# Split probabilities and values in a two-layer encoder kernel, and an output projection by row tile

## What was changed

The probabilities are copied by ACT to PH (fp32r, high part), and DVE writes the rest to PL; both have one buffer, in the place of PT's two. The values of an iteration are split once, by ACT (`v_high`) and DVE, into 128 columns, high beside low. For each key tile `output` issues two one-pass products, PH and PL against the same 128 columns. Partitions 0 to 63 of bank 5 then hold the high values' part, 64 to 127 the low values'. ACT copies the lower half to the result's place (`out_half`), DVE adds the upper one. In C the products of a sample head go by key tile over the query tiles in reach; the first covers all four, with zeros written once.

```diff
@@ ACT, attend
+                    if u >= 2 and br.units[u - 2][3]:
+                        out_half(l, br, it, u - 2)
                     act.wait_ge(p_turn.sem, p_turn.at(l, u0 + u))
...
-                        act.wait_ge(pv_mm.sem, pv_mm.at(l, br.hs0 + it * (2 * br.heads) + br.hs(u) - 2))
+                        act.wait_ge(pv_mm.sem, pv_mm.at(l, br.hs0 + it * (2 * br.heads) + br.hs(u) - 1))
...
-                    act.activation(PT[:, br.hs(u) % 2, k0:k0 + n, (t - t0) * P:(t - t0 + 1) * P],
+                    act.activation(PH[:, k0:k0 + n, (t - t0) * P:(t - t0 + 1) * P],
...
+            def out_half(l, br, it, u):
...
+                act.wait_ge(pv_mm.sem, pv_mm.at(l, br.hs0 + it * (2 * br.heads) + br.hs(u)))
+                if br.name != "X":
+                    act.wait_ge(o_out.sem, o_out.at(l, it * (br.heads // 2) + (br.pair0 + h // 2) - 1))
+                act.activation(o_of(br, h, s), bank[5][HD:P, 0:SEQS[s][1] * P], ACT.Copy).then_inc(o_half.sem, 1)
@@ DVE, attend
+                def low(u):
...
+                    dve.wait_ge(p_ev.sem, p_ev.at(l, u0 + u))
+                    dve.tensor_tensor(PL[:, k0:k0 + n, c], bank[3 + u % 2][:, 0:n * P].rearrange("p (k n) -> p k n", k=n),
+                                      PH[:, k0:k0 + n, c], ALU.subtract).then_inc(p_lo.sem, 1)
...
                     if u + ahead < nu:
                         maxima(u + ahead)
+                    if u:
+                        low(u - 1)
...
-                    if last and h % 2:
+                    if last:
                         due.append(u)
@@ PE, attend
-                    pe.wait_ge(p_ev.sem, p_ev.at(l, u0 + u))
...
+                    pe.wait_ge(p_lo.sem, p_lo.at(l, u0 + u))
...
+                    pe.wait_ge(v_lo.sem, v_lo.at(l, v_index(br, it)))
+                    pe.wait_ge(o_ev.sem, o_ev.at(l, n - 1))
...
+                        if br.name == "C" and nk == 4:
+                            q0, q1 = ((0, 4), (0, 3), (1, 4), (2, 4))[k]
+                            q0, q1 = q0 * P, q1 * P
+                        pe.matmul(bank[5][:, q0:q1], v_of(br, h, s, k), PH[:, k, q0:q1], start=k == 0, stop=False)
+                        ins = pe.matmul(bank[5][:, q0:q1], v_of(br, h, s, k), PL[:, k, q0:q1], start=False, stop=k == nk - 1)
...
-                    turn(u)
                     for v in due:
                         output(v)
+                    turn(u)
@@ SP: A and B's stores, C's stores, first branch load, expert loads
-                        store_gate(l, g, i)
                         if i == 0 and g % 2:
                             store_pair(l, g - 1)
+                        store_gate(l, g, i)
...
-                    if c % 3 == 2:
-                        store_pair(l, 8 + c // 3 * 2)
                     for i in range(4):
+                        if c % 3 == 1 and i == 2:
+                            store_pair(l, 8 + c // 3 * 2)
                         store_gate(l, 8 + c, i)
...
-                load_branch(0, fg_mm, 4 * NGATE - 1)
+                load_branch(0, lo_made, NGEMM - 1)
```

```diff
@@ PE
+                for i in range(NT):
+                    project(2 * i, 0, 4)
+                    if i == NSAMPLE + 1:
+                        turn_affinities(1)
+                    project(2 * i, 4, KD)
+                    if i >= 1:
+                        turn_h(i - 1)
+                    project(2 * i + 1, 0, 4)
+                    if i >= 1:
+                        route(i - 1)
+                    project(2 * i + 1, 4, KD)
+                turn_h(NT - 1)
+                route(NT - 1)
+                turn_affinities(0)
@@ DVE
+                for i in range(NT):
+                    if i >= 1:
+                        norm2(i - 1)
+                    if i == NSAMPLE + 1:
+                        affinities_in(1)
+                        best8(1, 0)
+                    residual(2 * i)
+                    if i == NSAMPLE + 1:
+                        for r in range(1, 4):
+                            best8(1, r)
+                    if i >= 1:
+                        affinity(i - 1)
+                    residual(2 * i + 1)
+                best8(1, 4)
+                norm2(NT - 1)
+                for r in range(5, 7):
+                    best8(1, r)
+                affinity(NT - 1)
+                best8(1, 7)
+                affinities_in(0)
+                for r in range(CAPS[0] // 8):
+                    best8(0, r)
```

More of the change, by code:

```diff
@@ L327, in build @@
         take = arena()
-        take("before_KC", [P, 4, NT, 256])
-        KC = take("KC", [P, NT, 256])
+        take("before_KC", [P, (4 * 256 + QR + KVR + ROPE) * NT])
+        KC = [take("KC0", [P, NT, P]), None]
+        take("before_KC1", [P, 3 * NTOK])
+        KC[1] = take("KC1", [P, NT, P])
         take = arena()
@@ L333, in build @@
         junk = take("junk", [P, QR + KVR])
-        take("before_K2", [P, NTOK * 8 - 4 * NTOK - QR - KVR])
+        take("before_VL2", [P, 5 * NTOK - 4 * NTOK - QR - KVR + NTOK])
+        VL2 = take("VL2", [P, NT, 2 * HD], F32R)
+        take("before_K2", [P, NTOK])
         K2 = take("K2", [P, 2, NTOK], F32R)
+        take = arena()
+        take("before_VLB", [P, 4, NT, 256])
+        VLB = take("VLB", [P, NT, 2, 2 * HD], F32R)
+        take = arena()
+        take("before_VLX", [P, 14 * NTOK + 192])
+        VLX = take("VLX", [P, MT, 4, 2 * HD], F32R)
+        take = arena()
+        take("before_PH", [P, (4 * 256 + QR + KVR + ROPE + 5 * P + P + 2 * P + 2 * P) * NT + 3 * 512])
+        PH = take("PH", [P, 4, 512], F32R)
+        PL = take("PL", [P, 4, 512], F32R)
         take = arena()
@@ L473, in build @@
         zk = Z[:, 2, :, 0:2 * HD]
-        k_twice = {"A": Z[:, 3, :, :].rearrange("p t (h c) -> p (t h) c", h=2),
-                   "C": KC[:].rearrange("p t (h c) -> p (t h) c", h=2)}
+        k_twice = {"A": [Z[:, 3, :, h * P:(h + 1) * P] for h in range(2)], "C": [KC[h][:] for h in range(2)]}
         SQ = PT[:].rearrange("p a b c -> p (a b c)")
@@ L690, in m_loads @@
                         load_m(ex, pos)
[L692 to L694 removed]
+                for i, t in enumerate(TILES):
+                    sp.wait_ge(r2_normed.sem, r2_normed.at(l, i))
                     sp.dma_start(x_acc[t * P:(t + 1) * P, :], X2[:, t, :]).then_inc(x_out.sem, 16)
[L696 to L701, removed]
+                    sp.dma_start(h_rows[t * P:(t + 1) * P, :], H2[:, i % 2, :]).then_inc(h_out[i % 2].sem, 16)
+                sp.wait_ge(out_mm.sem, out_mm.at(l, 11))
+                for pos in range(EARLY, MSLOTS):
+                    load_m(l * NE, pos)
                 with sp.Fori(0, NE - 1) as e:
@@ L953, in attend @@
                     gate_copy(l, g, i)
+                for u in (nu - 2, nu - 1):
+                    if br.units[u][3]:
+                        out_half(l, br, it, u)
             def squares_a(l):
@@ L1088, in _ @@
                                    accum_out=rst[:, t, 1:2]).then_inc(rl_exp.sem, 1)
+                    if t + 1 < NT:
+                        act.preload_act_table(ACT.Sqrt)
+                        mean_square(t + 1)
                 for pos in range(AHEAD):
@@ L1362, in outputs @@
                     n = it * (br.heads // 2) + (br.pair0 + h // 2)
[L1363 to L1374, removed]
+                    dve.wait_ge(o_half.sem, o_half.at(l, br.hs0 + it * (2 * br.heads) + br.hs(u)))
+                    out = o_of(br, h, s)
+                    dve.tensor_tensor(out, bank[5][0:HD, 0:SEQS[s][1] * P], out, ALU.add).then_inc(o_ev.sem, 1)
+                def low(u):
+                    h, s, t, last = br.units[u]
+                    k0, n = br.window(u)
+                    c = slice((t - SEQS[s][0]) * P, (t - SEQS[s][0] + 1) * P)
+                    dve.wait_ge(p_ev.sem, p_ev.at(l, u0 + u))
+                    dve.tensor_tensor(PL[:, k0:k0 + n, c], bank[3 + u % 2][:, 0:n * P].rearrange("p (k n) -> p k n", k=n),
+                                      PH[:, k0:k0 + n, c], ALU.subtract).then_inc(p_lo.sem, 1)
                 ahead = 2
@@ L1403, in attend @@
                         lo_quarter(l, LO_AT[per].index(u % per), *quarters[u // per])
+                low(nu - 1)
                 for u in due:
@@ L1516, in _ @@
                 dve.wait_ge(x_in2.sem, x_in2.at(l, 0))
                 dve.wait_ge(gn2_in.sem, gn2_in.at(l, 0))
-                for g in range(NT):
-                    residual(g)
-                for i in range(NT + 3):
-                    if i < NT:
-                        residual(NT + i)
-                    if 1 <= i <= NT:
-                        norm2(i - 1)
-                    if i >= 3:
-                        affinity(i - 3)
-                dve.wait_ge(aff_t.sem, aff_t.at(l, 0))
```

203 lines of the change are left out of this document (106 added, 97 removed).

## What the kernel has to compute

```
h = rms_norm(x);  z = h @ w_in
oa = mixer_a(z)      # 8 heads of 64, 2 kv heads, rotary, dense attention
ob = mixer_b(z)      # 8 heads, q/k 96 wide, v 64, low-rank projections, dense attention
oc = mixer_c(z)      # 8 heads of 64, 2 kv heads, window of +-128 keys, slopes, sink
ox = cross(z, mem)   # 4 heads of 64 against 256 memory rows
merged = sum over the four of sigmoid(gate_b) * (o_b @ w_branch_b)
x = x + merged @ w_out
h2 = rms_norm(x);  aff = softmax(h2 @ w_router)          # 16 experts
gate, idx = top_k(aff.T, cap)                            # cap 32 (prompt), 64 (sample)
x = x + scatter of gate * (silu(xs@wg) * (xs@wu)) @ wd   # xs = h2[idx]
```

## Baseline

| | |
|---|---|
| median of 3 runs | 3584.16 us (3582.19 to 3588.68) |
| profiled execution, its own time | 3589.76 us |
| span of its profile | 3588.0 us |
| PE busy | 3279.6 us (91%), 16644 records |
| PE weight loads | 2417.4 us (67%) |
| DVE busy | 1918.0 us (53%) |
| ACT busy | 1808.3 us (50%) |
| POOL busy | 380.4 us (11%) |

### One profiled run, no edit

One profiled execution on the slowest core, in us unless ns is written; L12 is line 12 of the kernel. 1 busy time (PEld: TensorE's weight loads), 2 busy tenths in 40 slices (PEclk: granted clock), 3 DMA queues, 4 the chain that ended last, 5 costly groups with the idle time before them and its releaser, 6 DMA issues.

```text
span 3588.0 us, 46589 instructions
## 1 busy us (share of the span) xinstructions
PE 3279.6 (91%) x16644; PEld 2417.4 (67%) x16644; DVE 1918.0 (53%) x2596; ACT 1808.3 (50%) x2875; POOL 380.4 (11%) x476
## 2 busy tenths in 40 slices
PE   4999999889999599999969999999999995999997
PEld 4976777677554477776669677777765554777765
DVE  3443343553242588888734433345523317888886
ACT  3346445544211477777643554444432124777775
POOL 0011001111000021111100110111110000111111
PEclk9999999999999699999979999999999997999999
DMA  5112111122622599999842121112126335999997
GB/s 198 50 42 71 46 59 37 51 70 96 224 91 102 195 366 371 370 376 370 308 157 61 54 66 44 43 42 67 57 92 237 109 117 213 364 372 374 370 376 276
DMA packets 340507, 626.43 MB, mean 175 GB/s; under 512 B 16768, under 2 KB 102784, under 8 KB 340256
## 3 DMA queue, kind: packets, MB, share of 16 engines
q1 hardware_dynamic: 332880, 595.19, 46.5%
q0 software_dynamic: 7472, 29.17, 3.3%
HBM read 564.54 MB, written 66.06 MB: 176 GB/s over the span
## 4 chain that ended last, share of the span: by engine, by line
PE 75%; DVE 6%; SPq 5%; ACT 5%; DMA 5%; issue 2%; DVEq 1%; POOL 1%; ACTq 0%; POOLq 0%
PE bank L1655 12%; PE bank L1595 11%; PE bank L1597 11%; PE bank L1596 11%; PE bank L1837 8%; PE bank L1848 5%; PE bank L1712 4%; SPq L678 4%; PE bank L1687 3%; PE bank L1679 3%; DMA mraw<-in_w_down_dram 2%; PE bank L1794 1%; PE bank L1707 1%; PE bank L1796 1%; DMA o_rows<-OS 1%
## 5 line engine op out<-in xcount | busy, mean ns | idle before, releaser
L1155 DVE TENSOR_TENSOR mlo<-mraw,whi 128x2048 fp32r<-128x2048 f32 x192 | 439.5, 2290 | 97.6 <-ACT whi L817 97.6
L1155 DVE TENSOR_TENSOR mlo<-mraw,wlo 128x2048 fp32r<-128x2048 f32 x192 | 439.3, 2289 | 49.9 <-ACT wlo L817 47.1
L1596 PE MATMUL bank<-mlo,xsT_hi 128*96 128x512 f32 x1024 | 403.3, 394 | 0.0
L817 ACT ACTIVATE wlo<-mraw 128x2048 fp32r<-128x2048 f32 x192 | 367.3, 1913 | 60.7 <-PE bank L1597 36.8
L817 ACT ACTIVATE whi<-mraw 128x2048 fp32r<-128x2048 f32 x192 | 366.9, 1912 | 52.4 <-PE bank L1597 34.5
L1655 PE MATMUL bank<-hT_lo,whi 128*128 128x512 f32 (+1 forms) x1024 | 383.6, 375 | 0.0
L1655 PE MATMUL bank<-hT_hi,whi 128*128 128x512 f32 (+1 forms) x1024 | 359.3, 351 | 12.0 <-ACT fgs L812 12.0
L733 POOL TENSOR_SCALAR PR<-PR,prec 128x256 f32<-128x256 f32 (+2 forms) x336 | 194.9, 582 | 1613.4 <-DVE prec L1387 1613.4
L1655 PE MATMUL bank<-hT_hi,wlo 128*128 128x512 f32 (+1 forms) x1024 | 351.3, 343 | 0.0
L1356 DVE TENSOR_REDUCE nmax<-bank 128x1 f32<-128x512 f32 (+1 forms) x240 | 135.0, 564 | 391.2 <-PE bank L1679 270.2
L1595 PE MATMUL bank<-whi,hT_hi 128*128 128x256 f32 (+1 forms) x1088 | 312.3, 287 | 6.8 <-issue 6.8
(11 more groups left out here) (230 smaller groups left out, 6325.9 us busy)
## 6 DMA issues: line engine op xcount, KB each, us to landing
mraw<-in_w_gate_up_dram SPq DMA_DIRECT2D x256, 1024.0 KB, 14.2
mraw<-in_w_down_dram SPq DMA_DIRECT2D x128, 1024.0 KB, 15.7
wraw<-in_w_in_dram SPq DMA_DIRECT2D x50, 1024.0 KB, 5.9
G<-g_cols SPq DMA_DIRECT2D x16, 1536.0 KB, 6.5
g_cols<-fgs SPq DMA_DIRECT2D x64, 256.0 KB, 2.0
wdir<-in_w_branch_dram SPq DMA_DIRECT2D x8, 1792.0 KB, 11.2
o_rows<-OS SPq DMA_DIRECT2D x24, 384.0 KB, 2.8
oT<-o_rows SPq DMA_DIRECT2D x2, 4608.0 KB, 15.1
```

The costliest lines, as they stand in the source:

```text
L817: act.activation(m_hi(pos), m_raw(pos), ACT.Copy).then_inc(hi_made.sem, 1)
L1155: dve.tensor_tensor(m_lo(pos), m_raw(pos), m_hi(pos), ALU.subtract)\
L1596: pe.matmul(out, lhs_hi, rhs_lo, start=False, stop=False)
```

## Forecast, written ahead of the run

It took PE in attention as paced by its own instructions. Terms -125 + 60 - 20 - 34 = -119 took the profiled 3589.76 to 3471; the median lies 5.6 lower: 3465 us, own range 3435 to 3495, wider range 3405 to 3530.

## Measured

The kernel now needs 1.7% less time.

The changed kernel takes 3520.86 us (median of 4 runs, 3516.29 to 3526.44), the kernel before 3583.18 in the same comparison: ratio 0.9825, 95% interval 0.9806 to 0.9844, 62 us less. The forecast was 119 less; 3520.86 lies in the range of 3405 to 3530, at its slow end, and outside the forecast's own 3435 to 3495. The profiled execution of the changed kernel took 3516.29 us.

A forecast was written before the change was run, and what follows sets the result against it.

The forecast's parts named there:

- Part 1: Attention's products of values and probabilities on PE: one-pass products save 125 us in two layers, bounds 105 to 130.
- Rival 5: Attention products: 128-column weight loads show in part, 0.12 us on each of 640 passes, 38 us, so 3503; chance 0.04.
- Part 2: Attention: PE's new waits for DVE's subtraction and at iteration ends and starts cost 60 us in two layers.
- its own sign: Attention: wrong as a whole if a layer's attention shortens by less than some 42 us net, or DVE dominates the chain.
- rival 1: Attention: added DVE and ACT operations set the pace, half of Part 1 is lost beyond the waits: 3527; chance 0.14.
- Rival 2: Attention: DVE's queue ahead of the subtraction costs 2.4 us at each of 112 products, slower than before: 3706; chance 0.03.
- Part 3: SP's queues in C: the first pair's result is stored earlier, 5 us at four places, 20 us saved.
- Part 4: Output projection and top-k, up to the first expert matmul: 17 us saved per layer, 34 in two (10 to 42).
- rival 4: Tail does not shorten: gather collides with weight loads, last tile's chain takes back the rounds' gain: 3499; chance 0.11.
- Rival 3: Attention: the new waits are covered, 0 in place of 60 us, so 3405; chance 0.12.

The follow-up runs named there:

- all three edits: Changed kernel with DVE's reciprocal earlier, ACT's lower-half copy one unit earlier, and at a head's last unit the subtraction before the maxima: 3463.19 us, ratio 0.9661.
- the reciprocal first: Changed kernel with DVE's reciprocal of unit u+1 moved ahead of the subtraction of unit u-1: 3497.20 us, ratio 0.9751.
- the half early: Changed kernel with ACT's copy of the lower half of a result one unit earlier, except a pair's first head: 3511.86 us, ratio 0.9804.

## Looking back

### Why the prediction was right or wrong

**Part 1, products: 125 worked out, 102.5 measured as busy time, 122.6 where PE waits less.** The step of a pass held. In a sample head of A after:

```profile
224.41 0.50 PE L1783 MATMUL bank<-PH,VL 128*128 128x512 f32 x1 [0.47 <-DVE PL L1426]
224.75 0.39 PE L1784 MATMUL bank<-PL,VL 128*128 128x512 f32 x1
...
226.13 0.39 PE L1784 MATMUL bank<-PL,VL 128*128 128x512 f32 x1
226.37 0.60 PE L1765 MATMUL bank<-ident,PR 128*128 128x128 f32 x4
...
226.72 0.48 PE L1754 MATMUL bank<-K,Q 128*128 128x512 f32 x1
```

From 224.75 to 226.37 seven passes take 1.62, 0.23 each; only the first, after a wait, takes 0.34. The transposes take 0.35. Rival 5 (weight loads that show) would have had 0.3 per pass. The loads themselves did grow, from 136 ns on average for 64 columns before to 187 for 128 after in A of the first layer, but no time comes of it: they lie under the passes. The Trainium skill (TensorE: Matmul & The Clock Gate, LDWEIGHTS) has P/1.2 ns for P columns, 53 and 107; the trace agrees with the growth (51 ns for 64 columns more), not with the loads' length.

**Part 2, the new waits: this is the step that failed.** It booked 42 us of new waits for the subtraction in two layers (14 and 7 a layer) and 18 at the starts of iterations. At the product PE waits 64.7 us, 53.6 more than the 11.1 that it waited there for ACT's copy before: inside the loops 10.4 in A, and 31.7 in B and C, where 8 were booked. At the turn the wait without the store's four stalls was 37.7 before and is 63.8 after, 26 more: 7.4 at the starts, where 18 were booked, 14 in A's loops (A's 19 us were to cover both places), and most of the rest in C's loops. Together with the stalls that went, PE's idle time should have risen by 40 (60 less 20); it rose by 63.6. The other 22 us or so are busy time that the products did not yet save in this kernel; they appear with fewer waits. By the prediction's terms A should have got 16 us shorter in two layers, B 24, C 36 (20 of them the store's) and X 10; measured are 0.6, 20.6, 10.0 and 7.6, so what is missing is nearly all in A and C. The error behind both is the first section's reading: that PE in attention is "paced by its own instructions". The rows of POOL's waits were not followed back to DVE, where reciprocals stood behind other work already. With a softmax loop that near to PE's pace, a shorter unit of PE is given back in waits, as in A, whose time did not change at all.

By its own sign the prediction is wrong as a whole: a layer's attention should have got some 42 us shorter, and got 16.9 and 22.0. That the time lies in the range is owed to the range, which reached toward rival 1; half of the forecast 119 us came.

Rival 1 (evacuation paces attention, 3527) had the size, 6 us off, but not quite the mechanism: DVE is busy 389 of 715 us in a layer's attention, and 57.7 us came back by order alone, with the same work. What remains is real: 37 us for the subtraction with all three edits. The Trainium skill (TensorEngine Tiling (Array Packing), PSUM Bottleneck) says, of a fourfold speedup of TensorE by tiling, that the PSUM copy may become the bottleneck; these 37 us, for a subtraction that reads PSUM, agree with it in kind. Rival 2 described this queue (maxima, quarter and result ahead of the subtraction), with 2.4 us per product; it was 64.7/112 = 0.6.

That all three edits land at 3463, where the forecast was 3465, does not save it: the forecast was for the order as written, and the reciprocal's part was to be had without the change.

**Part 3, the store: right.** In C of the first layer DVE stood 10.9 us in two places for the store, after none. The turn that answers to the one at 740.14 no longer waits 4.16:

```profile
730.06 0.55 PE L1765 MATMUL bank<-ident,PR 128*128 128x128 f32 x3 [0.18 <-POOL PR L768]
```

From score to score the two units there take 5.55 and 5.57 us in the two iterations instead of 11.04 and 12.06, 12 us in that layer; 10 were forecast. PE's two waits are 8.5 of it; in the 4 and 5 us behind them (741 to 745, 835 to 840 in the trace of before) the granted clock was 0.64 and 0.55.

**Part 4, the tail: right in sum (34 against 32.2 by the stages and 33.5 alone), with two errors that cancel.** The rows that answer to the earlier trace rows:

```profile
1165.51 1.28 DVE L1567 SCALAR_TENSOR_TENSOR H<-X,row_rt,g_n 128x1024 f32<-128x1024 f32 x1
...
1167.66 2.98 SPq L715 DMA_DIRECT2D mraw<-in_w_gate_up_dram  x3
1170.69 9.51 SPq L715 DMA_DIRECT2D mraw<-in_w_down_dram  x4
...
1175.42 0.42 DVE L1591 MAX8 val<-affT 16x8 f32<-16x256 f32 x1
...
1180.76 0.17 DVE L1622 CAST idf<-idu 16x32 f32<-16x32 uint32 x1
...
1191.56 0.90 PE L1976 MATMUL bank<-ident,XS 96*128 96x96 f32 x4 [10.05 <-DMA XS<-h_rows,ig]
...
1198.06 0.74 PE L1673 MATMUL bank<-whi,xsT_hi 128*96 128x512 f32 x1 [3.46 <-DVE mlo L1208]
```

From the norm of the last tile to the first prompt round it is 9.9 us where 12.5 were booked (1.4, 10.06 and 1.0). From the last round to the first expert product it is 17.3 where 13.6 were booked as unchanged: the gather runs under the seven loads, as rival 4 said, at 3.7 us a layer and not 17. Holding four loads back took the wait from 19.2 to 12.2, as in the kernel before. Rival 3 (waits covered) is out by the list of PE's waits.

### What to carry to other kernels

Before a faster matmul is booked in full, follow each wait of TensorE in that stage back to the instruction that came late, and see what stood in front of it on its own engine. A short instruction that others wait for (here a reciprocal of 0.15 us) belongs ahead of long ones that can wait, and an operand's evacuation ahead of work for two units on; here that order gave 57.7 us where the change had given 62. An added operation costs what stands behind it in its queue, and a stage with half-idle engines can still be bound by their order.

### What the hardware showed that was not expected

In the kernel with the reciprocal first PE once stood 2.07 us for the subtraction (297.96 to 300.02) and then ran the same eight passes at a step of 0.42 instead of 0.23. Start, us, instruction:

```profile
300.02 0.59 PE L1788 MATMUL bank<-PH,VL 128*128 128x512 f32 x1 [2.07 <-DVE PL L1426]
300.41 0.63 PE L1789 MATMUL bank<-PL,VL 128*128 128x512 f32 x1
300.84 0.63 PE L1788 MATMUL bank<-PH,VL 128*128 128x512 f32 x1
```

The granted clock of the stretches before, during and after it is the column behind POOL:

```profile
298.00:300.00 2.00, 0.00 (x0) 0.00 (x0) 1.29 (x3) 1.92 (x8) 0.67 (x2) 1.00 0.00 0
300.00:304.00 4.00, 3.98 (x13) 3.10 (x14) 0.69 (x1) 1.53 (x5) 0.17 (x1) 0.57 0.01 2
304.00:306.00 2.00, 2.00 (x18) 1.91 (x17) 1.34 (x3) 1.75 (x2) 0.38 (x1) 1.00 0.00 0
```

So most of 300 to 304 ran at the lower level, 1.2 GHz, right after the idle time, and this one wait cost 8 x 0.19 = 1.5 us more than its length. Over attention as a whole the granted clock is 0.98 to 0.99 both before and after the change, so the 46 us that are missing are not explained by it. It is not the same in every order, though. With the half early it is 0.97 in both layers:

```profile
201.32:911.02 709.70, 633.82 (x3666) 529.91 (x3667) 389.11 (x915) 393.68 (x981) 95.66 (x168) 0.97 0.19 63
1940.49:2648.24 707.75, 632.08 (x3667) 529.91 (x3667) 389.09 (x915) 393.79 (x981) 95.64 (x168) 0.97 0.19 63
```

PE's idle time there is 20.9 us less than in the changed kernel (151.6 against 172.5), and its busy time 11.6 more (1265.9 against 1254.3), so more than half of what the shorter waits gave was lost again. In all four runs of that kernel the clock over the whole run is 0.963 to 0.967, against 0.971 to 0.974 in the changed kernel; why it is lower, no run here shows.

The gather of 96 rows was held up by transfers that no order ties it to. In the changed kernel PE began 8.15 us after its issue (1183.41 to 1191.56), while the seven loads kept the DMA engines full (388 GB/s from 1180 to 1184); with all three edits it was 8.2 (1155.13 to 1163.34), and with four of the loads held back as well 4.25 (1153.73 to 1157.98).
